# Expert selection spread behind single dot products in a two-layer expert kernel

**Profiler page.** The page is one execution under the profiler, slowest core; times in us unless marked ns, Lnnn a source line. Parts: engine busy times, 40 slices in busy tenths (PEclk is TensorE's granted clock), DMA queues, the critical chain, the costliest instruction groups (busy, mean ns, idle before and its releaser), DMA issues.

```text
span 1865.9 us, 19366 instructions
## 1 busy us (share of the span) xinstructions
PE 1634.6 (88%) x6412; PEld 962.6 (52%) x6412; DVE 1053.7 (56%) x2710; ACT 555.3 (30%) x1673; POOL 633.0 (34%) x532
## 2 busy tenths in 40 slices
PE   9999999999998888888888789899798898877776
PEld 7888886976443444443443246554343444422232
DVE  4112202137656766666776654766676677676664
ACT  1111000102424333333334333433334333333332
POOL 1000000003444444344444430244445444455552
PEclk9999999999999999999999999999999999999999
DMA  9445338527999999999999995899999999999997
GB/s 255 129 120 164 103 136 301 184 91 299 391 415 422 421 421 421 417 417 417 416 416 394 422 374 209 336 387 403 419 420 421 421 422 411 422 422 421 397 422 299
DMA packets 153072, 642.57 MB, mean 344 GB/s; under 512 B 9987, under 2 KB 50067, under 8 KB 87180
## 3 DMA queue, kind: packets, MB, share of 16 engines
q0 software_dynamic: 74976, 540.92, 70.6%
q1 hardware_dynamic: 77996, 100.42, 16.2%
HBM read 640.19 MB, written 1.11 MB: 344 GB/s over the span
## 4 chain that ended last, share of the span: by engine, by line
PE 43%; DMA 35%; DVE 9%; issue 7%; ACT 4%; POOL 3%; DVEq 0%; POOLq 0%; SPq 0%; ACTq 0%
DMA arena<-in_peer_uv,arena 34%; PE ps L1247 15%; PE ps L882 7%; DVE arena L1727 4%; PE ps L905 4%; POOL arena L585 3%; PE ps L868 2%; PE ps L1124 2%; PE ps L930 2%; PE ps L857 2%; ACT arena L737 1%; PE ps L1181 1%; ACT arena L732 1%; PE ps L1088 1%; PE ps L1080 1%
## 5 line engine op out<-in xcount | busy, mean ns | idle before, releaser
L1247 PE MATMUL ps<-arena 128*128 128x512 f32 x2048 | 967.2, 618 | 206.9 <-ACT arena L737 205.8
L585 POOL DMA_INDIRECT arena<-in_peer_uv,arena x512 | 621.3, 1213 | 1017.3 <-PE ps L1247 578.5
L1727 DVE CUSTOM_DVE_ANT_0 arena<-xn,arena 128x1024 f32<-128x1024 f32 x512 | 622.2, 1225 | 370.9 <-DMA arena<-in_peer_uv,arena 359.7
L1247 PEld LDWEIGHTS ps<-arena 128*128 128x128 f32 x2048 | 381.2, 195 | 734.9 <-issue 395.8
L727 ACT ACTIVATE arena<-arena 128x2 f32<-128x2 f32 x252 | 51.3, 203 | 803.1 <-DVE arena L1727 802.9
L737 ACT ACTIVATE arena<-const,arena 128x128 f32<-128x128 f32 x504 | 174.7, 394 | 8.2
L732 ACT ACTIVATE arena<-arena 128x1 f32<-128x1 f32 x504 | 121.3, 288 | 8.2
L882 PE MATMUL ps<-hT,wbuf 128*128 128x256 f32 x512 | 111.5, 379 | 1.0 <-DMA wbuf<-in_w_in 1.0
L882 PEld LDWEIGHTS ps<-hT,wbuf 128*128 128x128 f32 x512 | 96.9, 190 | 14.6 <-issue 1.4
L1124 PEld LDWEIGHTS ps<-hT,wbuf 128*128 128x128 f32 x736 | 89.2, 192 | 21.1 <-issue 21.1
L1124 PE MATMUL ps<-hT,wbuf 128*128 128x128 f32 x736 | 89.4, 275 | 0.0
(11 more groups left out here) (206 smaller groups left out, 1260.3 us busy)
## 6 DMA issues: line engine op xcount, KB each, us to landing
wbuf<-in_w_in SPq DMA_DIRECT2D x36, 512.0 KB, 6.7
wbuf<-in_w_in SPq DMA_DIRECT2D x7, 2048.0 KB, 8.8
wbuf<-in_peer_w_q SPq DMA_DIRECT2D x6, 2048.0 KB, 21.1
arena<-in_peer_uv,arena POOLq DMA_INDIRECT x512, 12.5
wbuf<-in_conv_w_in SPq DMA_DIRECT2D x3, 2048.0 KB, 7.9
arena<-in_conv_w_in SPq DMA_DIRECT2D x3, 2048.0 KB, 17.7
wbuf<-in_attn_w_qkv SPq DMA_DIRECT2D x3, 2048.0 KB, 27.9
arena<-in_attn_w_o SPq DMA_DIRECT2D x3, 2048.0 KB, 14.5
```

The costliest lines, as they stand in the source:

```text
L585: pool.indirect_dma_start(ring[:, e % RING], None, A["peer_uv"], bass.IndirectOffsetOnAxis(ap=expert[:, unit % 2, e:e + 1], axis=0))\
L1247: last = mm(ps[t][:, s * 512:(s + 1) * 512], diag[:, e % RING], ring[:, e % RING, D + s * 512:D + (s + 1) * 512], start=False, stop=False, ...
L1727: last = nc.vector.tensor_tensor_reduce(out=ring[:, e % RING, 0:D], in0=xn[:, v // PEER_HEADS], in1=ring[:, e % RING, 0:D], scale=1.0, sca ...
```

**Timings so far.**

- median of 3 runs: 1870.12 us (1869.31 to 1871.71)
- profiled execution: 1867.69 us, span 1865.9 us
- busy: PE, DVE, ACT, POOL: 88%, 56%, 30%, 34%
- gathers (512), share of 16 DMA engines: 70.6%
- GB/s, 600 to 640, 640 to 700, then each 100 us to 1100: 422, 421, 419, 416, 417, 410
- GB/s, each 100 us from 1200 to 1800: 394, 419, 421, 417, 422, 410

**Reference program.**

```python
def _peer(xn, w_q, subkeys, u_tab, v_tab):
    ...
    q = (t @ w_q).reshape(n_tok, PEER_HEADS, 2, SUB_DIM)
    sc = jnp.einsum("thpd,hpnd->thpn", q, subkeys).astype(jnp.float32)
    sv, si = lax.top_k(sc, PEER_TOPK)            # 16 of 128 keys, twice
    cand = (sv[:, :, 0, :, None] + sv[:, :, 1, None, :]).reshape(n_tok, PEER_HEADS, PEER_TOPK * PEER_TOPK)
    ...
    top_v, pos = lax.top_k(cand, PEER_TOPK)      # 16 of 256 pairs
    idx = jnp.take_along_axis(cidx, pos, axis=-1)
    g = jax.nn.softmax(top_v, axis=-1)
    ...
        u = jnp.take(u_tab, ic, axis=0)
        h = jnp.einsum("cd,ced->ce", xc, u)
        a = gc.astype(xc.dtype) * jax.nn.gelu(h, approximate=False)
        return jnp.einsum("ce,ced->cd", a, jnp.take(v_tab, ic, axis=0))
```

**Patch.** The selection of the next unit's experts stands in nine pieces, one behind each dot product from the second to the tenth; before, it stood in five parts behind the second, fourth, sixth, eighth and tenth. The instructions of the selection are the same in number, size and order. The signal that a pair of dot products is done is given by the second product of the pair, as before, and now ahead of any piece behind it.

```diff
-                def top16(values, indices, src, n):
...
-                def topk_keys(v):
...
-                def topk_pairs():
...
                 def topk_experts(v):
 
                     unit = base + v
-                    for p in range(2):
-                        last = nc.vector.tensor_tensor(onehot[:, p], onehot[:, p],
-                                                       top_i[:, p].unsqueeze(1).to_broadcast([P, TOPK, TOPK]), ALU.mult)
-                    link(last)
...
+                def largest(values, indices, srcs, r):
+
+                    eight = slice(8 * r, 8 * r + 8)
+                    for value, src in zip(values, srcs):
+                        last = nc.vector.max(value[:, eight], src)
+                    linked(last)
+                    for value, index, src in zip(values, indices, srcs):
+                        last = nc.vector.max_index(index[:, eight], value[:, eight], src)
+                    linked(last)
+
+                def without_largest(values, srcs):
+
+                    for value, src in zip(values, srcs):
+                        last = nc.vector.match_replace(src, value[:, 0:8], src, LOWEST)
+                    linked(last)
+
+                def spread_keys():
+
+                    for p in range(2):
+                        last = nc.vector.tensor_tensor(onehot[:, p], onehot[:, p],
+                                                       top_i[:, p].unsqueeze(1).to_broadcast([P, TOPK, TOPK]), ALU.mult)
+                    link(last)
+
+                def select(v, piece):
+
+                    values, indices, srcs = key_views(v)
+                    if piece == 0:
+                        scores_of(v)
+                        largest(values, indices, srcs, 0)
+                    if piece == 1:
+                        without_largest(values, srcs)
+                    if piece == 2:
+                        largest(values, indices, srcs, 1)
+                    if piece == 3:
+                        topk_grid()
+                    if piece == 4:
+                        largest([sel_v], [sel_p], [cand], 0)
+                        without_largest([sel_v], [cand])
+                    if piece == 5:
+                        largest([sel_v], [sel_p], [cand], 1)
+                        first_largest()
+                    if piece == 6:
+                        topk_onehots()
+                    if piece == 7:
+                        spread_keys()
+                    if piece == 8:
+                        topk_experts(v)
...
-                        if v == UNITS - 1 and g >= UNIT_GROUPS - SINGLES and e % GROUP == 0:
+                        if e % GROUP == 1 or (v == UNITS - 1 and g >= UNIT_GROUPS - SINGLES):
                             last.then_inc(dots_done, 1)
-                    last.then_inc(dots_done, 1)
+                        if v < UNITS - 1 and 1 <= e < 10:
+                            select(v + 1, e - 1)
...
-                    if later and g == 0:
-                        scores_of(v + 1)
-                        topk_keys(v + 1)
-                    if later and g == 1:
-                        topk_grid()
-                    if later and g == 2:
-                        topk_pairs()
-                    if later and g == 3:
-                        topk_onehots()
-                    if later and g == 4:
-                        topk_experts(v + 1)
```

More of the change, by code:

```diff
@@ L1631, in linked @@
                     apart()
-                def top16(values, indices, src, n):
[L1635 to L1649, removed]
-                def topk_keys(v):
-                    top16(lambda p, r: top_v[:, p, 8 * r:8 * r + 8], lambda p, r: top_i[:, p, 8 * r:8 * r + 8],
-                          lambda p: scores[:, v // PEER_HEADS, 2 * (v % PEER_HEADS) + p], 2)
                 def topk_grid():
@@ L1660, in topk_grid @@
                                                  top_v[:, 1].unsqueeze(1).to_broadcast([P, TOPK, TOPK]), ALU.add))
-                def topk_pairs():
-                    top16(lambda p, r: sel_v[:, 8 * r:8 * r + 8], lambda p, r: sel_p[:, 8 * r:8 * r + 8], lambda p: cand, 1)
-                    nc.vector.tensor_scalar(small[:, 8:9], sel_v[:, 0:1], -1.0, None, ALU.mult).then_inc(topk_done, 1)
                 def first_experts(r):
@@ L1714, in topk_experts, with key_views @@
                     nc.vector.tensor_tensor(expert[:, unit % 2], key_ij[:, 0], key_ij[:, 1], ALU.add).then_inc(expert_ready, 1)
+                def key_views(v):
+                    return ([top_v[:, p] for p in range(2)], [top_i[:, p] for p in range(2)],
+                            [scores[:, v // PEER_HEADS, 2 * (v % PEER_HEADS) + p] for p in range(2)])
+                def largest(values, indices, srcs, r):
[6 more added lines that the diff above has]
+                    linked(last)
@@ L1753, in peer @@
                 scores_of(0)
-                topk_keys(0)
+                largest(*key_views(0), 0)
+                without_largest(key_views(0)[0], key_views(0)[2])
+                largest(*key_views(0), 1)
                 topk_grid()
```

**Forecast.** From about 560 to 1100 us and from about 1200 us on, the gathers' rate was taken to bound the kernel. 1870.1 us less 3.5 (dips) and 1 (second layer's start) gave 1865.6 us, range 1858.5 to 1871.0.

**Effect.** Run time stayed within half a per cent, down by 0.23%.

The kernel after takes 1867.53 us (median of 20 runs, 1864.04 to 1870.23) against 1871.26 us before (20 runs, 1868.17 to 1875.81). The ratio is 0.9977, with a 95% interval from 0.9971 to 0.9983: faster by 0.23%, or 3.7 us.

A forecast was written before the change was run, and what follows sets the result against it.

The forecast's parts named there:

- likeliest a gain of over 0.2%: Whole kernel: chance 0.50 of faster by over 0.2%, 0.39 within 0.2%, 0.11 slower by over 0.2%.
- 3.5 us from dips of the gathers in full flow: Stretches where gathers fall under 422 GB/s: pairs finishing roughly 1 us earlier win back a third of about 11 us.
- 11 us in sum: Loss to 422 GB/s over the table's stretches, without the two that hold a start or end of a layer.
- the lower clock that the step also named: TensorE's lower clock, named with its extra matmuls as also behind the dips, so only a third was credited.
- the pace of full flow: Gathers move 422 GB/s; each dot product waits 1.25 us for data after 1.23 us of work.
- 1 us from the start of the second layer: Ring filled before the dot products begin; the second pair comes about 1 us sooner, gaining another 1 us.
- Slower through later pairs: Third and fifth pairs end up to 1 us later; 0.15 us in 30 units gives 1874.6 us; slower: chance 0.11.

**Why the prediction held in its time and missed in its place.**

The main cause: at the start of each layer, the selection of both key lists held the third and fourth dot products up behind the second one, and TensorE, which is short of time there, idled. In three of the four units concerned it waited some 1.4 us longer than with the lists spread (2.20 against 0.83 us, and 2.85 against 1.49 us), and its clock fell more often. With only these key lists split in three, the kernel took 1866.5 us against 1871.9, ratio 0.997; with everything else split and the key lists whole it took 1873.4 us, ratio 1.0004.

- *The time.* Forecast was 1865.6 us, 4.5 us off 1870.1, likeliest a gain of over 0.2%. Measured was 1867.53 against 1871.26 us, a gain of 3.7 us or 0.23%. That the two lie so near is luck: 3.5 of the 4.5 us came from a step that the runs show to be worth nothing, and the starts of the layers, put at 1 us, made up for it.
- *3.5 us from dips of the gathers in full flow: wrong.* This step read windows under 422 GB/s as lost time, 11 us in sum. (The sum leaves out one stretch, 1200 to 1300 us, where the step speaks of two; with 1700 to 1800 us out as well it is 8.4 us.) But with the pieces in all units but the first two of each layer, the kernel took 1871.1 us against 1871.9, ratio 1.0001. In the worst dip shown, 295 GB/s in 1012 to 1016 us, the granted clock was 1.00, so the lower clock that the step also named is not behind it, and the dip cost the dot products around it no time. Those (VectorE's timeline, before) show it:

```profile
1004.00 1.23 DVE L1727 CUSTOM_DVE_ANT_0 arena<-xn,arena 128x1024 f32<-128x1024 f32 x1 [1.04 <-DMA arena<-in_peer_uv,arena]
...
1013.86 1.23 DVE L1727 CUSTOM_DVE_ANT_0 arena<-xn,arena 128x1024 f32<-128x1024 f32 x1 [0.91 <-DMA arena<-in_peer_uv,arena]
...
1018.97 1.22 DVE L1727 CUSTOM_DVE_ANT_0 arena<-xn,arena 128x1024 f32<-128x1024 f32 x1 [0.92 <-DMA arena<-in_peer_uv,arena]
...
1021.45 1.23 DVE L1727 CUSTOM_DVE_ANT_0 arena<-xn,arena 128x1024 f32<-128x1024 f32 x1 [1.25 <-DMA arena<-in_peer_uv,arena]
```

  All four waited for a gather, so they show when data landed. From the sixth product of the unit at 1004.00 to its thirteenth at 1021.45 are seven in 17.45 us, 2.49 us each, which is the pace of full flow. The bytes had come ahead: counted from the packets of the trace, all 65536 rows of the 512 gathers are on record, and the gathers that had landed before their product began fell from 2.2 at 1002 us to 1.0 at 1022 us. So the dip used up a reserve. That this cost time later shows nowhere: the layer's other thirteen units took 537.8 us before and 538.4 after.
- *1 us from the start of the second layer: the right mechanism, too small a size, and one layer forgotten.* In the first profiles of before and after, the first three units took 4.5 us less in the first layer and 2.9 us less in the second. The pair came 1.4 us sooner (5.68 against 7.05 us for its second product), as forecast. Three things were left out. TensorE is full behind the stop, so its idle time (2.20 us before, 0.83 after) is a loss of the limiting engine. And it recurs in the second unit, where the scores come late as well: there VectorE waits 5.0 us for them before the key lists, and the third product began 9.85 us after the second before, 6.81 us after. And TensorE's clock: in the first two units of each layer the granted clock was under 1.00 in 13 of 20 units with the key lists whole (five profiles), and in 1 of 12 with them spread (three profiles). At 1.00 in both first units of layer 2, the layer's first three units took 128.9 and 129.8 us with the lists whole, 125.9 to 127.2 us with them spread. The means differ by 2.9 us, near the 2.7 us that TensorE idled less (1.4 us in each of the two units). In layer 1 it idled less in the second unit alone (2.85 against 1.49 us); the rest of the 4.5 us goes with the clock, 0.96 in both units before and 1.00 after.
- *Slower through later pairs: it happened and cost nothing that can be seen.* In the first unit of layer 2 the tenth product began at 19.67 us instead of 18.76, yet the unit ended 2.1 us sooner. With these pieces spread and the key lists whole, the ratio was 1.0004.
- *What stays open.* The starts of both layers together took 262.0 to 264.4 us with the key lists whole there (five profiles) and 254.5 to 257.5 us with them spread (three profiles), some 7 us. Yet the medians of these three kernels gained 3.7 us (all pieces spread), 5.4 (the key lists alone) and 7.8 (the pieces in two units of each layer). The stretch between the layers may return 1 to 2 us of it, but its spread from run to run is larger than that. Whether the pieces in two units only are truly better than in all units (0.9959, 0.9944 to 0.9974, against 0.9977, 0.9971 to 0.9983) is not settled either: their later units took the same time within 2 us.

**What to carry to other kernels.**

Before a stop of an engine is priced, ask in which stretch the engine behind it is full and the ring between them short. Here the same selection cost up to about 2 us per unit (an estimate: the 4.5 us of layer 1 over its first two units, the clock included) where TensorE was full behind the stop and the ring fell to two or three gathers ahead, and nothing that can be seen where four or five stayed ahead; no run separates the two conditions. A dip in bytes per window is not yet lost time: see when the waiting consumers start, and how many gathers have landed ahead of them. And set one profile of a kernel beside its other runs, or a second profile, before a stage that differs by some us is put down to the change.

**What was unexpected in the hardware.**

TensorE's clock turns such a stop into a larger one in some executions. The same eight matmuls behind the same wait of 2.20 us at the start of layer 2, in the second and in the third profile of the kernel before:

```profile
1213.11 3.70 PE L1247 MATMUL ps<-arena 128*128 128x512 f32 x8 [2.20 <-ACT arena L737]
```

```profile
1214.14 5.40 PE L1247 MATMUL ps<-arena 128*128 128x512 f32 x8 [2.20 <-ACT arena L737]
```

The second of them ran partly at the lower of the two levels (granted 0.79 over the 8 us around it) and took 1.70 us more; the gather for the third slot then left 13.85 instead of 12.30 us after the layer's first product. In three of the five profiles with the key lists whole in this unit it was 5.40 us. In the three with them spread, where the wait is 0.83 us, it was always 3.70. So splitting the stop took away its own 1.4 us, and in some executions the clock's 1.7 us behind it. The Trainium skill (TensorE: Matmul & The Clock Gate, Part 1, on the clock gate) says that the array runs at either half or full rate by how busy it has lately been, and that the number of matmuls of one and the same kernel that run at the lower rate varies from run to run. The 3.70 and 5.40 us of one and the same kernel agree.
